# A bitwise top-k search on VectorE: each counting pass as a 16-bit mask and a sum over a copy in PSUM

### What does this kernel compute?

```python
def reference(x, c, w_ada, ...):
    h = rmsnorm(x, g_pre) * (1 + scale) + shift
    q, k, v, g_att, q_i, k_i, w_i, u_glu, g_conv = split(h @ w_in)
    y_att = dsa_sparse_attention(q, k, v, q_i, k_i, w_i) * silu(g_att)
    y_conv = conformer_conv(u_glu, ...) * silu(g_conv)
    return x + gate * rmsnorm(concat([y_att, y_conv]) @ w_out, g_post)

def dsa_sparse_attention(...):       # for each query t
    iscore = einsum('bth,bths->bts', w_i, relu(einsum('bthd,bsd->bths', q_i, k_i)))
    iscore = where(causal, iscore, -1e30)
    _, sel = top_k(iscore, 256)      # 256 of 1024 keys
    s = q . k[sel] / 8 - slope * dist, masked to valid keys
    return softmax(s) @ v[sel]
```

### Which lines change?

The second half of the digits (512 of 1024) is copied once into a PSUM bank as float32. A pass over the digits is now two instructions: a comparison over the first half that writes a 16-bit mask and no count, and, once it is done, a comparison over the PSUM half that adds the mask to its result and sums the row. The first pass, over `xs`, stays whole. The extraction of the lower digits is split in the same way, its second half written to PSUM. The digits take bank 0, so the score products turn in three banks instead of four, and the value row and value bias move to bank 7, with another wait.

```diff
--- before.py
+++ after.py
@@ -335,8 +335,10 @@
         BANK_KEYS = 1
         AG_BANK = (5, 6, 7, 4, 5, 6, 7, 4)
         BANK_Q, BANK_GC, BANK_GA, BANK_LN, BANK_CONV, BANK_PW2, BANK_GATE, BANK_OUT = 5, 6, 7, 5, 3, 3, 7, 5
-        BANK_ROW, BANK_VB = 0, 0
-        SCORE_BANK = (0, 1, 2, 4)
+        BANK_ROW, BANK_VB = 7, 7
+        SCORE_BANK = (1, 2, 4)
+        BANK_DIGITS = 0
+        NSB = len(SCORE_BANK)
 
         GROUPS = (range(0, 4), range(4, 6), range(6, 8))
         O_BANK = [4, 4, 4, 4, 7, 7, 4, 4]
@@ -623,7 +625,7 @@
 
             def value_row():
 
-                pe.wait_ge(s_relu, NI)
+                pe.wait_ge(s_th, CC)
                 for k in range(KC):
                     last = nc.tensor.matmul(psum[0:1, BANK_ROW, 0:HD], shift8[:, k:k + 1], kv_w[:, k, P:KV], start=(k == 0),
                                             stop=(k == KC - 1))
@@ -691,11 +693,11 @@
             pe.wait_ge(s_gaw, 16)
             pe.wait_ge(s_th, CC)
             for n in range(2 * NH):
-                if n >= 4:
-                    pe.wait_ge(s_sce, n - 3)
-                if n == 2:
+                if n >= NSB:
+                    pe.wait_ge(s_sce, n - NSB + 1)
+                if n == 1:
                     pe.wait_ge(s_gkept, 2)
-                bank = SCORE_BANK[n % 4]
+                bank = SCORE_BANK[n % NSB]
                 nc.tensor.matmul(psum[:, bank, :], q[:, n // 2, :], k_hi[:, halves(n % 2)], start=True, stop=False)
                 nc.tensor.matmul(psum[:, bank, :], q[:, n // 2, :], k_lo[:, halves(n % 2)], start=False, stop=True)\
                     .then_inc(s_sc, 1)
@@ -994,7 +996,7 @@
 
             for n in range(2 * NH):
                 act.wait_ge(s_sc, n + 1)
-                nc.scalar.activation(sc[:, n // 2, halves(n % 2)], psum[:, SCORE_BANK[n % 4], :], ACT.Copy,
+                nc.scalar.activation(sc[:, n // 2, halves(n % 2)], psum[:, SCORE_BANK[n % NSB], :], ACT.Copy,
                                      scale=2.0 ** (n // 2 + 1) * HD ** -0.5).then_inc(s_sce, 1)
                 for c in range(CC):
                     if SWISH_AFTER[c] == n:
@@ -1239,7 +1241,9 @@
 
 
 
-            upper_int = upper[:].bitcast(I16)
+            digits = psum[:, BANK_DIGITS, :]
+            upper_int = (upper[:, 0:HALF].bitcast(I16), digits)
+            lower_int = (lower[:, 0:HALF], digits)
             halves_of = xs[:].bitcast(U16)
             rounds = [0]
 
@@ -1262,12 +1266,21 @@
                     conv_sum()
                 if r == GC_ROUND:
                     conv_gate()
-                step(V.tensor_scalar(tie[:], digit, at_least, None, ALU.is_ge, ALU.add, accum_out=cnt), True)
+                if r == 0:
+                    step(V.tensor_scalar(tie[:], digit, at_least, None, ALU.is_ge, ALU.add, accum_out=cnt), True)
+                else:
+                    held, apart = digit
+                    step(V.tensor_scalar(tie[:, 0:HALF], held, at_least, None, ALU.is_ge), False)
+                    step(V.scalar_tensor_tensor(out=tie[:, HALF:T], in0=apart, scalar=at_least, in1=tie[:, 0:HALF],
+                                                op0=ALU.is_ge, op1=ALU.add, accum_out=cnt), True)
 
             count(xs[:], 0.0)
             link(V.tensor_scalar(sign, cnt, float(TOPK), 2.0, ALU.is_ge, ALU.mult))
             link(V.tensor_scalar(sign, sign, -1.0, None, ALU.add))
-            V.tensor_scalar(upper[:], xs[:].bitcast(BF16)[:, 1::2], sign, 0.0, ALU.mult, ALU.add)
+            n_dve[0] += 1
+            V.tensor_scalar(upper[:], xs[:].bitcast(BF16)[:, 1::2], sign, 0.0, ALU.mult, ALU.add).then_inc(s_dve, 1)
+            dve.wait_ge(s_dve, n_dve[0])
+            V.tensor_copy(digits, upper[:, HALF:T].bitcast(I16))
             V.memset(cand, float(1 << 14))
 
             link(V.tensor_scalar(wanted, sign, TOPK - (T + 1) / 2, (T + 1) / 2, ALU.mult, ALU.add))
@@ -1282,9 +1295,13 @@
 
             for bit in range(14, -1, -1):
                 search_bit(upper_int, bit, cand)
-            step(V.tensor_scalar(tie[:], upper_int, cand, None, ALU.is_gt, ALU.add, accum_out=cnt), True)
-            V.scalar_tensor_tensor(out=lower[:], in0=upper_int, scalar=cand, in1=halves_of[:, 0::2],
-                                   op0=ALU.is_equal, op1=ALU.mult)
+            step(V.tensor_scalar(tie[:, 0:HALF], upper_int[0], cand, None, ALU.is_gt), False)
+            step(V.scalar_tensor_tensor(out=tie[:, HALF:T], in0=upper_int[1], scalar=cand, in1=tie[:, 0:HALF],
+                                        op0=ALU.is_gt, op1=ALU.add, accum_out=cnt), True)
+            low = halves_of[:, 0::2]
+            for a in range(2):
+                V.scalar_tensor_tensor(out=lower_int[a], in0=upper_int[a], scalar=cand, in1=low[:, halves(a)],
+                                       op0=ALU.is_equal, op1=ALU.mult)
             V.tensor_scalar(found.bitcast(I32), cand, float(1 << 16), None, ALU.mult)
             V.tensor_scalar(tiny, cand, 128.0, 2.0 * T, ALU.is_lt, ALU.mult)
             link(V.tensor_tensor(wanted, wanted, cnt, ALU.subtract))
@@ -1295,7 +1312,7 @@
             link(V.tensor_tensor(found, found, sign, ALU.mult))
             lower_bits = drop.bitcast(I32)
             for bit in range(15, -1, -1):
-                search_bit(lower[:], bit, cand if bit else lower_bits)
+                search_bit(lower_int, bit, cand if bit else lower_bits)
 
             V.tensor_tensor(theta.bitcast(I32), lower_bits, found.bitcast(I32), ALU.bitwise_or).then_inc(s_theta, 1)
             dve.wait_ge(s_theta, 1)
```

### Where does the old version spend its time?

The page is one execution under the profiler, slowest core; times in us unless marked ns, Lnnn a source line. Parts: engine busy times, 40 slices in busy tenths (PEclk is TensorE's granted clock), DMA queues, the critical chain, the costliest instruction groups (busy, mean ns, idle before and its releaser), DMA issues.

```text
span 202.0 us, 3158 instructions; the slowest of 8 cores (199.0 to 202.0 us)
## 1 busy us (share of the span) xinstructions
PE 175.7 (87%) x1160; PEld 145.4 (72%) x1160; DVE 135.2 (67%) x292; ACT 88.6 (44%) x195; POOL 61.5 (30%) x95
## 2 busy tenths in 40 slices
PE   0279999999998999999999981699999898899970
PEld 0158897995877899999999921566884488896920
DVE  2200445665044689999999999999999799652123
ACT  2042382804443651784399011259464473731130
POOL 3990000009001021888638800255120045000001
PEclk9999988986699988888899989769899899669998
DMA  6999999999999999918994900000005800000002
GB/s 110 281 327 323 330 353 345 317 352 352 336 336 346 347 328 337 298 58 233 284 269 181 384 7 0 3 0 0 2 0 195 314 14 0 0 5 0 0 0 104
DMA packets 6351, 37.72 MB, mean 187 GB/s; under 512 B 704, under 2 KB 832, under 8 KB 3904
## 3 DMA queue, kind: packets, MB, share of 16 engines
q1 hardware_dynamic: 6336, 37.52, 56.6%
HBM read 36.99 MB, written 0.52 MB: 186 GB/s over the span
## 4 chain that ended last, share of the span: by engine, by line
DVE 46%; PE 40%; issue 4%; DMA 4%; ACT 3%; DVEq 0%; POOLq 0%; POOL 0%; SPq 0%; ACTq 0%
DVE tie L1265 20%; PE psum L450 11%; PE psum L755 5%; PE psum L427 5%; DVE yc L1207 4%; DMA scale_w<-w_scale 4%; PE psum L776 4%; DVE pr L1329 3%; DVE small L1279 3%; PE psum L740 3%; DVE small L1281 3%; PE psum L496 2%; PE psum L525 2%; PE psum L442 2%; DVE gat L1317 1%
## 5 line engine op out<-in xcount | busy, mean ns | idle before, releaser
L450 PE MATMUL psum<-kvp,xt 128*128 128x192 f32 x128 | 26.4, 365 | 0.9 <-ACT kvp L828 0.8
L450 PEld LDWEIGHTS psum<-kvp,xt 128*128 128x128 f32 x128 | 23.8, 214 | 2.7 <-issue 1.4
L1421 POOL TENSOR_TENSOR yp<-yp,prod 128x256 f32<-128x256 f32 x30 | 21.9, 732 | 7.9 <-ACT prod L911 5.7
L911 ACT ACTIVATE prod<-u,colt 128x128 f32<-128x128 f32 x60 | 18.5, 391 | 6.6 <-DVE u L1216 6.2
L1265 DVE TENSOR_SCALAR_CACHE_REDUCE tie<-lower,small 128x1024 f16<-128x1024 uint16 x16 | 20.5, 1278 | 0.5
L550 PE MATMUL psum<-h,ag_w 128*128 128x158 f32 x128 | 20.6, 329 | 0.0
L550 PEld LDWEIGHTS psum<-h,ag_w 128*128 128x128 f32 x128 | 20.4, 216 | 0.2
L1265 DVE TENSOR_SCALAR_CACHE_REDUCE tie<-upper,small 128x1024 f16<-128x1024 int16 x15 | 19.1, 1273 | 0.2
L755 PEld LDWEIGHTS psum<-v,pt 128*128 128x128 f32 x128 | 17.5, 219 | 0.5 <-ACT pt L1019 0.2
L755 PE MATMUL psum<-v,pt 128*128 128x64 f32 x128 | 17.5, 298 | 0.0
L1103 DVE TENSOR_TENSOR sqacc<-sqacc,sq 128x1024 f32<-128x1024 f32 x7 | 8.6, 1223 | 8.7 <-ACT sq L835 8.6
(11 more groups left out here) (202 smaller groups left out, 352.3 us busy)
## 6 DMA issues: line engine op xcount, KB each, us to landing
scale_w<-w_scale SPq DMA_DIRECT2D x4, 1024.0 KB, 15.4
xt<-x_t SPq DMA_DIRECT2D x8, 512.0 KB, 20.2
shift_w<-w_shift SPq DMA_DIRECT2D x4, 1024.0 KB, 26.0
ag_w<-w_ag SPq DMA_DIRECT2D x4, 1024.0 KB, 23.2
gate_w<-w_gate SPq DMA_DIRECT2D x8, 512.0 KB, 11.6
wo<-w_out SPq DMA_DIRECT2D x2, 2048.0 KB, 9.6
q_w<-w_q SPq DMA_DIRECT2D x1, 2048.0 KB, 27.3
gc_w<-w_gc SPq DMA_DIRECT2D x1, 2048.0 KB, 18.5
```

Of the source, the lines that this page charges most:

```text
L450: last = nc.tensor.matmul(psum[:, b // 2, (b % 2) * KV:(b % 2 + 1) * KV], xt[:, j, b * P:(b + 1) * P], kvp[:, j % 2, :], start=(j == 0 and ...
L911: ins = nc.scalar.activation(prod[:, step % PRODS, c, :], u[:, 2 * pair + c, k:k + P], ACT.Copy, scale=col("w_dw", TAPS * (2 * pair + c) + k))
L1421: add = G.tensor_tensor(yp[:, cs, :], yp[:, cs, :], part, ALU.add)
```

### How long did it take before?

| what | us |
|---|---|
| measured time, median of 2 runs (205.94 and 210.3) | 208.12 |
| the profiled execution's own time | 203.8 |
| its span, slowest of 8 cores (199.0 to 202.0) | 202.0 |
| busy: TensorE / VectorE / ScalarE / GpSimd | 175.7 / 135.2 / 88.6 / 61.5 |
| first counting pass starts | 73.41 |
| fourth score product starts on TensorE | 133.45 |
| last round of the search ends | 149.66 |

### What was predicted before the run?

VectorE's search and TensorE's chain were taken to bound the attention loop; TensorE about 1.9 us late (0.7 + 1.9 - 0.67), some perhaps made up or offset by an earlier sum, gave next to no change: 208.3 us, range 204.0 to 212.0.

### Did it help?

The edit cost 3.5% of the run time.

The changed kernel took 213.83 us (median of 12 runs), against 208.39 us for the kernel before (10 runs). The ratio is 1.0346, 95% interval 1.0232 to 1.0461: slower. The ratio leaves out the executions that a die at a lower granted clock made longer, so it is not the quotient of the two medians (1.026, or 5.4 us). The profiled execution took 211.49 us (203.8 before).

The account below looks back on a forecast made before the run.

Parts of the forecast that it names:

- the cost of GpSimd beside the split passes: Upper rounds beside GpSimd's additions: about nine passes' masks held up, costing 3 us more.
- Cost of an undisturbed pass: VectorE's counting passes: 1.15 us against 1.32 from start to start, 0.17 saved in each of 32, 5.4 in all.
- What holds the mask up: Masks beside GpSimd's additions: held up like a VectorE tap, 0.69 us beside them and 0.35 without.
- The forecast for this: Convolution sum at round 19: 3.2 us saved less 3.9 lost, so TensorE's chain starts 0.7 later.
- The threshold: End of VectorE's search for the 256th score: 1.5 us saved, worth nothing because TensorE is late at the attention loop.
- The score banks: Fourth score product on TensorE: with three banks it waits for the first copy, about 1.9 us lost.
- the late start: TensorE at the attention loop: late by 0.7 + 1.9 - 0.67, about 1.9 us.
- the second hope: Ahead of the convolution sum: if GpSimd's additions hurt less, the sum comes up to 3 us earlier.
- The path: VectorE's search and, from 125.5 us, TensorE's chain both lead to the final attention loop; TensorE's lateness makes the threshold's gain worthless.
- The rival for slower: Mask at one element a cycle: pass 1.56 us, 7.7 more in all, kernel about 218; slower by over 2% 0.23.

### Why was the prediction wrong?

The forecast was next to no change, 208.3 us with a range of 204.0 to 212.0; the kernel took 213.83 us, and the ratio to the kernel before is 1.0346 (1.023 to 1.046).

The main cause: the fast mask waits for GpSimd's running operation, which the whole count never did, and more of VectorE's other work now meets GpSimd's busy time, all ahead of the convolution sum on which TensorE waits. That sum came 56.3 us after the first count instead of 51.9. With GpSimd's additions cut to one column in both kernels, the same change moved it from 45.2 to 44.8. With a fourth score bank given back and the split passes kept, the kernel was still 1.74% slower than before (0.6 to 2.9%). The second cause is the score bank that was taken away: with the banks part alone the kernel was 1.14% slower (0.5 to 1.8%). These intervals overlap, and the two parts together make 2.9 of the 3.46%. Nor is the first much larger in every trace: where the granted clock was 1.00 ahead of the sum, the split passes moved it by 2.1 us (54.3 to 56.4), and the bank waits are 2.4. How much of the measured time is TensorE's granted clock stays open: between cores at an equal clock of 0.90 to 0.93 the changed kernel was only some 1.8% longer (207.2 us against 203.5, and 205.8 against 202.2).

The step that failed is the cost of GpSimd beside the split passes: it was put at 3 us, for masks alone, and the taps of the convolution, which the change doesn't touch, at nothing. On the core that set the changed kernel's time (core 6) the taps lost 4.3 us and the masks of the upper rounds 2.4.

- **Cost of an undisturbed pass.** Forecast 1.15 us for both instructions in place of 1.32. The mask took 0.35, the other half 0.75 and 0.08 for its count; from round to round it was 1.68 us (122.73 to 124.41) instead of 1.82. So 0.14 is saved, not 0.17. That the mask is fast was right: 353 ns for 512 elements where a step of one column takes 211, so 142 ns for the elements, or 3.6 in a nanosecond. The whole pass took 1278 ns for 1024, which by the same sum is 0.96 in a nanosecond.
- **What holds the mask up.** It was foreseen that GpSimd would hold up masks, at 3 us for nine passes. The masks lost 2.4 us over the upper rounds on core 6 (15 x (511 - 353) ns). Not foreseen was that the 28 taps on the same core would take 20.1 instead of 15.8 us, 4.3 more. A whole count, 1.28 us that GpSimd never delayed, used to let more than one 0.73 us addition pass between taps. Now only 0.75 us of a round is free of such waits, so VectorE reaches the next instruction that GpSimd can hold up while an addition runs (read from the order of the rows, not tried by itself); and it is still in its taps when the 2.35 us subtraction starts, beside which one tap took 2.52. The sum for core 6 up to the convolution sum: 2.4 + 4.3 in waits, 0.7 for the copy of the digits, 0.1 for the split extraction, less 19 x 0.14 = 2.7, makes 4.8; measured 56.32 - 51.32 = 5.0. The forecast for this was 0.7. Core 6 is one of the five whose taps missed the subtraction before; on the three others one tap already took 2.07 us before and all taps 17.7 to 17.9 (20.1 to 20.2 after), and the sum moved by 2.8 to 3.1.
- **Which instructions wait.** By the Trainium skill, page SBUF — State Buffer, section "Who interferes with whom", VectorE contends with GpSimd for a shared port pair in its two-port modes, and with two SBUF inputs when GpSimd's instruction reads SBUF. By the Trainium skill, page VectorE: DVE Perf Modes, section "The perf-mode tier table", tensor_scalar on bf16 data in SBUF gets the fourfold mode. The traces agree with the first: the half that reads PSUM and one SBUF tensor took 751 ns on average over 31 passes beside the same additions, the whole count 1274, while on core 6 masks of the upper rounds went from 350 to 910 ns and taps from 350 to 2520. With the second goes the mask on 16-bit integers, 353 ns.
- **The threshold.** Forecast 1.5 us sooner, it came 4.1 later (82.0 instead of 77.9 us after the first count). From the sum on, 13 rounds should have saved 1.8; they saved nothing (25.6 to 26.0 us before, 25.5 to 26.3 after, over the cores), because GpSimd's steps of the normalisation now hold up masks, whose mean over the lower digits was 461 ns on core 6 (16 x (461 - 353) ns is 1.7 us).
- **The score banks.** The wait of the fourth score product for the first copy was forecast at 1.9 (the two times given, 133.45 and 135.5, are 2.05 apart) and was 1.83. Missed was the sixteenth: it needs the copy that ScalarE makes behind its sum of signs, 0.36 to 0.63 more over the cores. The change of banks alone reproduced both on six of eight cores.
- **From the late start to the forecast.** The forecast's own terms made TensorE 1.9 us late at the attention loop, so 210.0 us; 208.3 was reached by hoping that TensorE makes some of it up later or that GpSimd's additions hurt less. No row stood behind that, and the second hope ran the wrong way.
- **The path.** That TensorE's chain from the sum to the attention loop sets the end, so that an early threshold is worth nothing, was right for the changed kernel: TensorE had no idle time ahead of the loop on any core. The loop's start, counted from the first count, moved by 5.6 us in the mean over the cores: 4.0 from the sum and 1.6 in the chain behind it, where the two bank waits took 2.4. Idle time ahead of the loop on three cores before (0.67 to 1.32 us) took up part of these; the granted clock in that stretch (0.75 to 0.86 before, 0.76 to 0.90 after) also differed, and its share isn't settled. With the fourth bank given back, four cores did wait ahead of the loop, for the first exponential.
- **The rival for slower.** A mask at one element a cycle was priced by the comparison of the whole row with the threshold, 1187 ns before, read as a rate. That reading was wrong: the same instruction took 753 ns after. In the kernel before it started at 149.87 while GpSimd multiplied until 150.51. It was a wait, not a rate. The kernel did get slower, but not by this rival: the mask ran fast.

### What carries over to other kernels?

Before a VectorE instruction is sped up by a form that GpSimd can hold up, list what GpSimd does in that stretch. Count every instruction of the round that GpSimd can hold up, not the new one alone (here the taps lost 4.3 us, the masks 2.4): a slow instruction that never waits for GpSimd, as the whole count here, gives GpSimd time to work at no cost to VectorE. An untried way is to keep such a split for stretches where GpSimd is idle, or to move GpSimd's work first. And before one of several rotating PSUM banks is taken away, look for the one copy that stands behind a long detour on the engine that empties them (here 0.63 us at the sixteenth score product).

### What did the runs show that was not expected?

- A mask of 512 16-bit elements takes 353 ns undisturbed, but one of the later rounds took 1310 ns (from 139.51 us) behind a single GpSimd operation on 512 float32 columns (139.37 us, 1.30 us).
- A faster TensorE can go with a later VectorE. With whole passes and three banks, six cores had a granted clock of 1.00 in the 36 us behind the first count and their convolution sum at 54.3 us, two had 0.81 to 0.84 and their sum at 51.0 and 51.4. On the former GpSimd's subtraction began 36.5 to 36.6 us after the first count, inside the taps (one took 2.40), on the latter at 39.2 and 39.6, behind them. The cores of the kernel before show two groups as well, by the same meeting: 50.6 to 52.0, and 53.3 to 53.5 us where a tap took 2.07. That the clock moved the subtraction is read from these cores; no run changed it alone.
- A comparison over 1024 float32 elements that writes 16-bit values takes 753 ns, and took some 1190 only on cores where GpSimd was already multiplying when it began (9 of the 64 core traces).
